# The compression of cached pages as three split products, with its buffers in the lent weight ring

## What was changed

- The first product of the cached pages is made of three: pages and weights are split in a high part (a copy by ScalarE to the reduced format) and a low part (a subtraction by VectorE). The pages' parts are also put in the order of the columns, so that what moves into TensorE is contiguous. Of the two steps in flight each has its own high part; the low part has one buffer.
- The buffers lie in the ring: slots 0 and 1 the high parts, slot 2 the low part, slot 3 the high part of the weights; the weights' low part takes the place of the weights. So the four slots from the output's first on are not fetched in the projection, but in the prompt's attention, behind the first sample's keys on SyncE's queue.
- The prompt's segments stay in full precision. Keys and values are multiplied one after the other, and their second product comes after the first step of the cached pages.
- A page buffer is free when the low part has been made, and no longer when the product is done.
- In `qk_norms`, SyncE issues the compression's weights and first pages ahead of the stores, and no longer behind them.
- The loops over pairs are unrolled.

```diff
+        ring_at = nc.sbuf_base - RING * SLOT * 4
+        def over(name, shape, at):
+            return nc.alloc_sbuf_tensor_at("sb_" + name, shape, F32R, offset=at)
...
# project_stage, SyncE
-                        fetch(sp, n0 + at + RING)
+                        if not (layer and n0 + at + RING >= first_of["out1"]):
+                            fetch(sp, n0 + at + RING)
...
# qk_norms, SyncE
                 def _(sp):
+                    load_first(sp)
                     store(sp, io["o_kcvc"], kcvc[:])
...
                     sp.wait_ge(loads.sem, loads.at(32))
                     sp.wait_ge(centred.sem, centred.at(1))
                     store(sp, io["o_kskw"], kskw[:])
-                    load_first(sp)
...
# load_pair
-                if p == NPG * s and used is not None:
-                    eng.wait_ge(logit_ready.sem, used)
+                if p == NPG * s and n >= 2:
+                    eng.wait_ge(c_low.sem, c_low.at(n - 1))
...
# compress
+                w1s = (over("w1_high", [P, 2, 2, 8, P], ring_at + 3 * SLOT * 4)[:], mlp["w1_low"][:])
+                c_highs = [over(f"c_high{i}", [P, 8, 512], ring_at + i * SLOT * 4)[:] for i in range(2)]
+                c_lows = over("c_lows", [P, 8, 512], ring_at + 2 * SLOT * 4)[:]
...
# compress, TensorE, one step
+                    def one(n):
+                        i = n % 2
+                        pe.wait_ge(c_high.sem, c_high.at(2 * n + 2))
+                        if n >= 2:
+                            pe.wait_ge(weight_ready.sem, weight_ready.at(n - 1))
+                        passes = ((0, 0), (1, 0), (0, 1)) if n else ((0, 0), (0, 1), (1, 0))
+                        for w, x in passes:
+                            if x:
+                                pe.wait_ge(c_low.sem, c_low.at(n + 1))
+                            if w and n < 2:
+                                pe.wait_ge(seq_ready.sem, seq_ready.at(3 + n))
+                            for m in range(2):
+                                for a in range(8):
+                                    mm = nc.tensor.matmul(PS[:, 2 * i + m, :], w1s[w][:, i, m, a, :],
+                                                          c_lows[:, a, :] if x else c_highs[i][:, a, :],
...
+                    one(0)
+                    prompt_second()
+                    one(1)
+                    pe.wait_ge(turned_read.sem, turned_read.at(3))
+                    for n in range(N):
+                        if n >= 1 and n + 1 < N:
+                            one(n + 1)
+                        second(n)
...
+                def by_row(n, s):
+                    src = C[n % 2][:, NPG * s:NPG * s + NPG].rearrange("p g v a s -> p a (g v) s")
+                    at = slice(256 * s, 256 * s + 256)
+                    return [src] + [to[:, :, at].rearrange("p a (q s) -> p a q s", s=8)
+                                    for to in (c_highs[n % 2], c_lows)]
...
# compress, ScalarE: the high part of step n; called for step n + 2 between the bank's copy and the gelu of step n
+                    def high(n):
+                        for s in range(2):
+                            arrived = (value_in if s else page_in)[n % 2]
+                            act.wait_ge(arrived.sem, arrived.at(LOADED * (n // 2 + 1)))
+                            if n >= 2:
+                                act.wait_ge(logit_ready.sem, logit_ready.at(n - 1))
+                            src, to, _ = by_row(n, s)
+                            nc.scalar.activation(to, src, ACT.Copy).then_inc(c_high.sem, 1)
...
# compress, VectorE: the low part of step n; called for step n + 1 ahead of the addition of step n
+                    def low(n):
+                        if n:
+                            dve.wait_ge(logit_ready.sem, logit_ready.at(n))
+                        for s in range(2):
+                            dve.wait_ge(c_high.sem, c_high.at(2 * n + s + 1))
+                            src, big, to = by_row(n, s)
+                            last = nc.vector.tensor_tensor(to, src, big, ALU.subtract)
+                        last.then_inc(c_low.sem, 1)
...
# sparse_prompt, SyncE
                     load_first_keys(sp)
+                    for n in range(RING):
+                        fetch(sp, first_of["out1"] + n)
                     store(sp, io["o_wink"], io["win_k"][:, LS:WIN, :])
```

More of the change, by code:

```diff
@@ L1741, in odd_stage @@
                     halves = sb("halves", [P, P], F32, early)
-                    mlp = {"w1": sb("w1", [P, 2, 2, 8, P], F32, early), "w2": sb("w2", [P, 2, 64], F32, early),
+                    w1 = sb("w1", [P, 2, 2, 8, P], F32, early)
+                    w1_low = over("w1_low", [P, 2, 2, 8, P], nc.sbuf_base - SLOT * 4)
+                    mlp = {"w1": w1, "w1_low": w1_low, "w2": sb("w2", [P, 2, 64], F32, early),
                            "b1": sb("b1", [P, 2], F32, early), "b2k": sb("b2k", [P, 1], F32, early),
@@ L1888, in qk_norms, with load_pair @@
             centred.close(1)
-        def load_pair(eng, C, pages, g, i, s, used=None):
+        c_high = signal("c_high")
+        c_low = signal("c_low")
+        def load_pair(eng, C, pages, g, i, s):
+            n = 2 * g + i
             for p in range(NPG * s, NPG * s + NPG):
                 at = g * (2 * NPG) + p
-                cell = pages[0:1, at:at + 1] if isinstance(at, int) else pages[0:1, bass.ds(at, 1)]
-                page = eng.value_load(cell, min_val=0, max_val=NPOOL - 1)
+                page = eng.value_load(pages[0:1, at:at + 1], min_val=0, max_val=NPOOL - 1)
                 src = io["cmp_k"] if i == 0 else io["cmp_v"]
-                if p == NPG * s and used is not None:
-                    eng.wait_ge(logit_ready.sem, used)
+                if p == NPG * s and n >= 2:
+                    eng.wait_ge(c_low.sem, c_low.at(n - 1))
                 eng.dma_start(C[i][:, p, :, :, :].rearrange("p v a s -> p (v a s)"),
@@ L1915, in compress @@
                 rsc = free2[:, 1024:1024 + 2 * 528].rearrange("p (t n) -> p t n", t=2)
-                A1p = free[:, 1544:1544 + 4 * 17].rearrange("p (v n) -> p v n", v=4)
-                hidp = free[:, 1624:1624 + 64].rearrange("p (v n) -> p v n", v=4)
+                A1p = [free[:, 1544 + 136 * i:1612 + 136 * i].rearrange("p (v n) -> p v n", v=4) for i in range(2)]
+                hidp = [free[:, 1616 + 136 * i:1680 + 136 * i].rearrange("p (v n) -> p v n", v=4) for i in range(2)]
                 LOADED = 16 * NPG
                 PAIRS = NB // 2
+                N = 2 * PAIRS
                 block = stage.enter_context(nc.Block(no_gpsimd_drain=True))
@@ L1929, in _ @@
                             .then_inc(loads.sem, 16)
-                    with sp.Fori(1, PAIRS) as g:
+                    for g in range(1, PAIRS):
                         for i in range(2):
-                            load_pair(sp, C, pages, g, i, 0, logit_ready.at(i - 1) + 2 * g)
+                            load_pair(sp, C, pages, g, i, 0)
                     sp.wait_ge(loads.sem, loads.at(256))
@@ L1936, in _ @@
                 def _(pool):
-                    load_pair(pool, C, pages, 0, 1, 1)
-                    with pool.Fori(1, PAIRS) as g:
+                    for g in range(PAIRS):
                         for i in range(2):
-                            load_pair(pool, C, pages, g, i, 1, logit_ready.at(i - 1) + 2 * g)
+                            if g or i:
+                                load_pair(pool, C, pages, g, i, 1)
                 @block.tensor
@@ L1960, in _ @@
                                 rhs = PX[:, i, :, :].rearrange("p v (n a) -> p v n a", a=8)[:, :, :, a]
-                                mm = nc.tensor.matmul(PS[:, 2 * i + m, 0:64], w1[:, i, m, a, :], rhs,
+                                mm = nc.tensor.matmul(PS[:, 6 + i, 64 * m:64 * m + 64], w1[:, i, m, a, :], rhs,
                                                       start=(a == 0), stop=(a == 7))
                         mm.then_inc(chosen.sem, 1)
-                        pe.wait_ge(chosen.sem, chosen.at(4 * i + 4))
@@ L1965, in _ @@
[L1965 to L1972, removed]
@@ L1973, in _ @@
-                        mm.then_inc(turned.sem, 1)
[L1974 to L1983, removed]
-                        mm.then_inc(logit_ready.sem, 1)
@@ L1986, in second, with prompt_second @@
[L1986 to L1989, removed]
+                    def prompt_second():
+                        pe.wait_ge(expanded.sem, expanded.at(1))
+                        for v in range(4):
+                            mm = nc.tensor.matmul(PS[64 * (v % 2):64 * (v % 2) + 64, 4, (v // 2) * 16:(v // 2) * 16 + 16],
+                                                  w2[:, 0, :], hidp[0][:, v, :], start=True, stop=True)
+                        mm.then_inc(turned.sem, 1)
+                        pe.wait_ge(expanded.sem, expanded.at(2))
+                        for v in range(4):
```

(115 more changed lines are left out.)

## The computation

```python
def compress(x, w1, b1, w2, b2):
    B, T, H, dh = x.shape
    nseg = T // CMP_STRIDE                                   # 16
    seg = x[:, :nseg * CMP_STRIDE].reshape(B, nseg, CMP_STRIDE, H, dh).transpose(0, 1, 3, 2, 4)
    seg = seg.reshape(B, nseg, H, CMP_STRIDE * dh)
    r = CMP_BLOCK // CMP_STRIDE                              # 2
    w1s = w1.reshape(r, CMP_STRIDE * dh, w1.shape[-1])
    nb = nseg - r + 1
    hid = b1
    for m in range(r):
        hid = hid + jnp.einsum('bnhf,fe->bnhe', seg[:, m:m + nb], w1s[m])
    return jax.nn.gelu(hid) @ w2 + b2

k_cmp = rms(compress(kc_all, cmp_w1[0], cmp_b1[0], cmp_w2[0], cmp_b2[0]), qk_g[1])
v_cmp = compress(vc_all, cmp_w1[1], cmp_b1[1], cmp_w2[1], cmp_b2[1])
```

## Baseline

| what | before |
| --- | --- |
| time, median of 3 (lowest, highest) | 1933.68 us (1928.07, 1936.27) |
| time of the profiled execution | 1929.68 us |
| its span | 1928.1 us |
| granted TensorE clock, mean of the span (share of full) | 0.925 |
| PE, DVE, ACT, POOL busy | 1700.3, 765.0, 621.0, 117.0 us |
| 1240 to 1288 us (normalisation, the prompt's compression): PE busy, granted clock, moved | 28.48 us, 0.57, 178 GB/s |
| 1288 to 1405 us (the cached pages): PE busy, granted clock, moved | 117.00 us, 0.99, 108 GB/s |
| 1425 to 1480 us (attention of the prompt): PE busy, moved | 44.58 us, 194 GB/s |
| 1480 to 1500 us (its end): moved | 0 GB/s |

### One profiled run, no edit

The page is one execution under the profiler, slowest core; times in us unless marked ns, Lnnn a source line. Parts: engine busy times, 40 slices in busy tenths (PEclk is TensorE's granted clock), DMA queues, the critical chain, the costliest instruction groups (busy, mean ns, idle before and its releaser), DMA issues. The chain is left out here.

```text
span 1928.1 us, 33470 instructions
## 1 busy us (share of the span) xinstructions
PE 1700.3 (88%) x13640; PEld 1478.4 (77%) x13640; DVE 765.0 (40%) x1027; ACT 621.0 (32%) x920; POOL 117.0 (6%) x242
## 2 busy tenths in 40 slices
PE   4999999965557999999999999869977576999999
PEld 3999999942335799999999999854444244699999
DVE  2444335233225444445444344100047355254433
ACT  3333334332211233334333334411046233143332
POOL 0000000012310000000000000102200222000000
PEclk8999999987767999999999999969978787999999
DMA  9597546346920566434753346434432465353430
GB/s 388 207 276 303 211 168 264 132 162 213 351 74 25 218 238 243 175 138 169 319 234 147 142 177 265 144 121 139 123 138 111 138 206 152 134 216 142 165 132 28
DMA packets 72414, 353.09 MB, mean 183 GB/s; under 512 B 11567, under 2 KB 36927, under 8 KB 56416
## 3 DMA queue, kind: packets, MB, share of 16 engines
q1 hardware_dynamic: 60880, 316.91, 44.0%
q0 software_dynamic: 11264, 33.76, 5.5%
q10 hardware_dynamic: 144, 0.59, 0.1%
HBM read 344.60 MB, written 18.03 MB: 188 GB/s over the span
## 5 line engine op out<-in xcount | busy, mean ns | idle before, releaser
L448 DVE TENSOR_TENSOR sb_Wlow<-sb_ring,sb_Whigh 128x2048 fp32r<-128x2048 f32 x158 | 362.0, 2292 | 406.9 <-ACT sb_Whigh L445 406.9
L445 ACT ACTIVATE sb_Whigh<-sb_ring 128x2048 fp32r<-128x2048 f32 x158 | 301.6, 1910 | 309.0 <-PE PS L536 183.5
L536 PE MATMUL PS<-sb_Hhigh,sb_Whigh 128*128 128x320 f32 x1344 | 226.8, 311 | 0.7 <-DVE sb_Wlow L448 0.7
L536 PE MATMUL PS<-sb_Hlow,sb_Whigh 128*128 128x320 f32 x1344 | 224.5, 309 | 0.0
L536 PE MATMUL PS<-sb_Hhigh,sb_Wlow 128*128 128x320 f32 x1344 | 224.4, 309 | 0.0
L536 PEld LDWEIGHTS PS<-sb_Hhigh,sb_Whigh 128*128 128x128 f32 x1344 | 203.5, 188 | 4.5 <-issue 3.6
L536 PEld LDWEIGHTS PS<-sb_Hlow,sb_Whigh 128*128 128x128 f32 x1344 | 204.2, 188 | 0.0
L536 PEld LDWEIGHTS PS<-sb_Hhigh,sb_Wlow 128*128 128x128 f32 x1344 | 204.1, 188 | 0.0
L640 ACT ACTIVATE sb_H<-PS 128x320 f32<-128x320 f32 x88 | 38.5, 437 | 421.7 <-PE PS L536 408.9
L683 DVE TENSOR_TENSOR sb_H<-sb_H,PS 128x320 f32<-128x320 f32 x88 | 42.9, 488 | 256.6 <-ACT sb_H L640 256.6
L536 PE MATMUL PS<-sb_Ghigh,sb_Whigh 128*128 128x320 f32 x704 | 119.1, 310 | 0.0
(11 more groups left out here) (416 smaller groups left out, 1876.8 us busy)
## 6 DMA issues: line engine op xcount, KB each, us to landing
sb_ring<-w_slots SPq DMA_DIRECT2D x119, 2048.0 KB, 8.6
sb_s_K<-sb_kT SPq DMA_DIRECT2D x32, 256.0 KB, 6.1
sb_s_K<-sb_kT POOLq DMA_DIRECT2D x32, 256.0 KB, 5.7
sb_s_V<-sb_v SPq DMA_DIRECT2D x32, 256.0 KB
sb_s_V<-sb_v POOLq DMA_DIRECT2D x32, 256.0 KB, 5.6
sb_KS<-slc_kT SPq DMA_DIRECT2D x64, 128.0 KB, 2.4
sb_C<-cmp_k POOLq DMA_DIRECT2D x32, 128.0 KB, 2.8
sb_C<-cmp_k SPq DMA_DIRECT2D x32, 128.0 KB, 2.6
```

The lines of the kernel that those rows point to most:

```text
L445: nc.scalar.activation(Ws[0][:, b], columns, ACT.Copy).then_inc(high_done.sem, 1)
L448: nc.vector.tensor_tensor(Ws[1][:, b], columns, Ws[0][:, b], ALU.subtract).then_inc(low_done.sem, 1)
L536: mm = nc.tensor.matmul(to, Ws[w][:, b, q % KT, i, :], ins[x][:, q, :], start=(first and (w, x) == PASSES[0] and q == tiles[0]), stop=(las ...
```

## Expected

TensorE was taken to set the time where the change acts. Gains of 21.5 us in the stretch, 3 in the normalisation and 4.5 in the prompt's part, less 1 for the ring, made about 28: 1906 us, range 1896 to 1921.

## Measured

Change in run time: -1.5%.

The median fell from 1934.71 us (1928.07 to 1936.27, 4 runs) to 1906.85 us (1895.39 to 1909.09, 4 runs): a ratio of 0.9851, 95% interval 0.9805 to 0.9896, 27.9 us at the medians.

A forecast was written before the change was run, and what follows sets the result against it.

The forecast's parts named there:

- Three split products of 0.225 to 0.238 us in place of each full-precision one: First product of cached pages: three split products replace each 0.885 us one; stretch takes 94 to 99 us, not 117.8.
- Making the split parts on ScalarE and VectorE fits beside the products: Cached pages: two ACT copies and two DVE subtractions, 1.91 and 2.29 us each, fit a step of about 11.5 us.
- The normalisation stage about 3 us shorter: Stage before the compression: with the first pages issued ahead of its stores, it ends some 3 us sooner.
- The prompt's part from 23.5 to 19 us: Compression's prompt products: run back to back, second layer after the first page product, 23.5 us shrink to about 19.
- 0 to 4 us lost because the ring is fetched late: Prompt's attention: four 2 MB slots, 8.6 us each, fetched there; sample stage's keys queue behind, costing 0 to 4 us.
- The way to lose: Pages freed late hold up eight steps by 3 us each, samples' loads queue behind the ring: gain gone, 1945 us possible.

## Afterwards

### Why the prediction was right, and which reason was missing

The main cause of the 27.9 us: the stretch in which TensorE multiplies the cached pages went from 117.8 to 97.7 us, because three products of split numbers whose moving columns lie one behind the other take 0.70 us where one full-precision product took 0.87 (two records, 0.435 us apart). It takes both halves of the change. With full precision put back alone the stretch was 118.4 us; with the split kept but the parts left in the pages' order (what moves into TensorE is then runs of 8 numbers, 64 apart), 116.7; with full precision on pages in the columns' order, 119.8; only split and ordered together, 97.7.

- *Three split products of 0.225 to 0.238 us in place of each full-precision one, a stretch of 94 to 99 us.* The numbers held (0.233 us, 97.7 us). (The full-precision product itself was put at 0.885 us, from durations of rows that overlap; by the starts it is 0.871.) Per step 13.9 us became 11.2, which is 21.8 us for the eight; 0.9 us of that are taken up by the prompt's second layer, which now lies in the stretch, and some 0.8 us by slower first products. The reason given was only half of it: the rate was taken from the dense stages by counting columns and naming the format. There the moving operand lies in order, in the kernel before the pages did not, and the prediction never asked whether that matters. In runs of 8 numbers a product took 0.285 us, and three of them cost as much as one in full precision (0.854 against 0.871). The forecast was right because the change also reorders.
- *Making the split parts on ScalarE and VectorE fits beside the products.* True: TensorE was busy for all 97.7 us. The room is small, though. With one of the three products left out, the stretch fell to 81.5 us and not to 67, since the next high part waited up to 7.5 us for pages and the gelu behind it held up TensorE twice, for 9.0 us in all.
- *The normalisation stage about 3 us shorter.* 4.2 us, 24.0 to 19.8. With the loads put back behind SyncE's stores it was 24.0 again, so their place in SyncE's order is the cause.
- *The prompt's part from 23.5 to 19 us.* 18.5. The two gaps in which TensorE waited for a gelu and the second layer, about 2.5 us each (before, 9.6 us lay between the starts of two rows of 7.1 us, and 2.5 us between the second row's end and the first cached product), are closed: one row of 13.9 us. This was read from the two traces and not undone by itself.
- *0 to 4 us lost because the ring is fetched late, in the prompt's attention.* The 34 us of transfers that were reckoned with were too many: the prediction took the time to landing of one slot, 8.6 us, four times, and the four together took about 20 us at over 400 GB/s. So the DMA was idle again before the samples' attention began, and that stage took 141.8 us against 142.1. The prompt's attention took 80.5 us against 78.9, at a granted clock of 0.79 against 0.82. In the five other runs, all with the late fetch, it took 79.4 us at 0.83, 79.9 and 80.0 at 0.81, 82.0 at 0.79 and 84.5 at 0.76. So at a clock like the one before the fetch costs some 0.5 to 1 us there; that the rest is the clock is argued from these seven lengths, and why the clock differed is not shown.
- *The way to lose* (pages freed late hold up each step by 3 us, keys and values queue behind the ring) did not come: TensorE waited for nothing in the stretch.

The sum of stages, -4.17 - 4.95 - 20.11 + 1.21 for the rest, is the 28.0 us found; 28 were forecast. That the two agree to the tenth is luck: the forecast had 3 us for the normalisation, 4.5 for the prompt's part, 21.5 for the stretch and a loss of 1, so its terms were off by 1.2, 0.5, 1.4 and 0.2 us, and these cancel.

### What to carry to other kernels

A rate taken from another stage holds only if the operands lie there as they lie here: compare the access pattern, not just the columns and the format. Before full precision is replaced by split products, look at what moves: here the copy that makes the high part could also put it in order, at the same 1.9 us, and without that the three cheaper products would have brought 1 to 2 us. And a single time of this kernel moves by more than the smaller terms (1895.39 to 1909.09 us in four executions), so read those from the lengths of stages.

### What the runs showed of the hardware that was not expected

- Moving 512 numbers in runs of 8, 64 apart, cost a split product 0.285 us against 0.233 in one piece, 22% more; a full-precision product took 0.87 us either way (stretches of 118.4 and 119.8 us). A limit on how fast such runs are read, 0.285 us for 512 numbers, would stay hidden behind the 0.435 us of a full-precision record; this fits the rows and is argued, not shown.
- A stage that the change doesn't reach took 54.7 to 64.4 us: the linear attention of layer 0, from its first product to the first product of the dense stage behind it. In the execution after the change and in two of the experiments' it took 64.3 to 64.4 us at a granted clock of 0.53, in the execution before 59.0 at 0.62, in the three others 54.7 to 54.8 at 0.66. Its first 25 us ran at 0.50 in all seven; then the clock came back sooner in some, and 16 products of 64x512 near the end took 7.1 us in the execution after the change and 3.7 in one of the three. These are about 10 of the 15 us by which the starts of the normalisation stage differ (1232.4 to 1247.7 us). Why the clock came back at different times is not shown.
- The clock came back late. In the normalisation stage TensorE was busy for 9.3 of 19.8 us at a granted clock of 0.67, and in the prompt's part, busy for 16.6 of 18.5 us, it was 0.50, the lower of its two levels (1.2 GHz). The first 16 products of cached pages still took 6.2 us (1283.76 to 1289.91 us), later ones 3.7 to 3.8; from 1288 to 1290 us the granted clock was 0.77, and from 1290 us on 1.00.
